# The output projection's contraction in two halves, and one expert chunk loaded between them

**Profiler page.** One profiled execution on the slowest core, in us unless ns is written; L12 is line 12 of the kernel. 1 busy time (PEld: TensorE's weight loads), 2 busy tenths in 40 slices (PEclk: granted clock), 3 DMA queues, 4 the chain that ended last, 5 costly groups with the idle time before them and its releaser, 6 DMA issues.

```text
span 1182.2 us, 14032 instructions
## 1 busy us (share of the span) xinstructions
PE 1104.1 (93%) x5473; PEld 446.0 (38%) x5473; DVE 350.7 (30%) x752; ACT 163.6 (14%) x314; POOL 56.8 (5%) x88
## 2 busy tenths in 40 slices
PE   7999999999999999989898989898989898989896
PEld 3787756643233333322232322232323222222222
DVE  3436267242312212222212121212121212121214
ACT  2332161311010101000100010001000100000003
POOL 3120000210000000000000000000000000000000
PEclk9899999999999999999999999999999999999999
DMA  9891289999999999999999999999999999999994
GB/s 350 334 309 72 77 351 352 344 376 412 429 429 431 429 432 429 432 430 432 429 431 431 431 431 429 432 429 432 429 432 430 431 430 431 430 430 431 428 431 185
DMA packets 47096, 462.18 MB, mean 391 GB/s; under 512 B 6545, under 2 KB 9809, under 8 KB 19146
## 3 DMA queue, kind: packets, MB, share of 16 engines
q1 hardware_dynamic: 40354, 445.24, 89.8%
q0 software_dynamic: 5760, 13.65, 3.3%
q10 hardware_dynamic: 952, 2.88, 0.6%
HBM read 460.82 MB, written 5.78 MB: 395 GB/s over the span
## 4 chain that ended last, share of the span: by engine, by line
PE 56%; DMA 39%; DVE 3%; ACT 1%; issue 1%; SPq 1%; DVEq 0%
PE bank L1499 27%; DMA arena<-in_w_up 17%; DMA ring<-in_w_up 17%; PE bank L1379 6%; PE bank L1523 4%; PE bank L975 3%; DMA arena<-in_w_down 3%; PE bank L952 3%; PE bank L1292 2%; PE bank L870 2%; DMA ring<-in_w_ada 2%; PE bank L1492 2%; PE bank L1048 1%; PE bank L1032 1%; PE bank L1385 1%; PE bank L894 1%
## 5 line engine op out<-in xcount | busy, mean ns | idle before, releaser
L1499 PE MATMUL bank<-arena 128*64 128x512 f32 x1024 | 239.9, 600 | 11.9 <-DMA arena<-in_w_up 11.3
L1499 PE MATMUL bank<-ring,arena 128*64 128x512 f32 x1024 | 240.0, 601 | 11.0 <-DMA ring<-in_w_up 9.8
L1499 PEld LDWEIGHTS bank<-arena 128*64 128x64 f32 x1024 | 67.2, 136 | 164.9 <-issue 149.7
L1499 PEld LDWEIGHTS bank<-ring,arena 128*64 128x64 f32 x1024 | 66.0, 136 | 164.8 <-issue 137.6
L1523 PE MATMUL bank<-arena 128*64 128x512 f32 x512 | 114.8, 596 | 9.2 <-DMA arena<-in_w_down 9.2
L1523 PE MATMUL bank<-ring,arena 128*64 128x512 f32 x512 | 114.6, 596 | 9.0 <-DMA ring<-in_w_down 9.0
L2045 DVE TENSOR_SCALAR arena<-bank 128x256 f32<-128x256 f32 x64 | 24.2, 420 | 275.5 <-PE bank L1499 275.5
L1379 PE MATMUL bank<-arena,mods 128*128 128x512 f32 (+1 forms) x204 | 93.7, 630 | 0.9 <-DVE arena L2072 0.9
L824 ACT ACTIVATE arena<-arena 128x512 f32<-128x512 f32 x32 | 20.2, 630 | 495.0 <-DVE arena L2045 495.0
L2034 DVE TENSOR_TENSOR x<-x,bank 128x512 f32<-128x512 f32 x64 | 44.0, 688 | 145.9 <-PE bank L1379 145.9
L870 PE MATMUL bank<-const,arena 128*128 128x128 f32 (+3 forms) x348 | 50.7, 285 | 20.3 <-DMA ring<-in_w_down 7.6
(11 more groups left out here) (328 smaller groups left out, 795.2 us busy)
## 6 DMA issues: line engine op xcount, KB each, us to landing
ring<-in_w_up SPq DMA_DIRECT2D x64, 2048.0 KB, 34.1
arena<-in_w_up SPq DMA_DIRECT2D x64, 2048.0 KB, 34.3
ring<-in_w_down SPq DMA_DIRECT2D x32, 2048.0 KB, 33.6
arena<-in_w_down SPq DMA_DIRECT2D x31, 2048.0 KB, 33.4
ring<-in_w_ada SPq DMA_DIRECT2D x24, 1024.0 KB, 13.4
ring<-in_w_in SPq DMA_DIRECT2D x4, 2048.0 KB, 14.9
ring<-in_w_in SPq DMA_DIRECT2D x3, 1024.0 KB, 17.3
arena<-in_state_hgrn POOLq DMA_DIRECT2D x8, 256.0 KB, 8.4
```

The source lines that it names most:

```text
L1499: mm = pe.matmul(B[2 * e + c % 2][64 * a:64 * a + 64, :], lhsT=xTe[:, k, 64 * e:64 * e + 64], rhs=big(PER * s + n)[:, r, 512 * c:512 * (c ...
```

**Starting point.**

- time, median of 3: 1183.83 us (1180.34 to 1188.38)
- the profiled execution's own time: 1183.96 us
- its span: 1182.2 us
- TensorE matmul busy: 1104.1 us (93%)
- VectorE busy: 350.7 us (30%)
- ScalarE busy: 163.6 us (14%)
- chain that ended last: PE 56%, DMA 39%, DVE 3%, ACT 1%
- HBM read: 460.82 MB
- granted TensorE clock, mean: 0.993

**Reference program.**

```python
D_MODEL = 1024; SEQ = 256; DEC_BATCH = 8; N_EXPERTS = 32; TOP_K = 4; D_FF = D_MODEL
sh1, sc1, gt1, sh2, sc2, gt2 = split(silu(c) @ w_ada + b_ada, 6)
h = rmsnorm(x, g_mix) * (1.0 + sc1) + sh1
z = h @ w_in                                   # attention and HGRN2 inputs
o_a = rmsnorm(sink_attention(...), g_attn_out) # 512 wide
o_h = rmsnorm(hgrn(...), g_hg_out) * silu(g_h) # 512 wide, new states are outputs
x = x + gt1 * (concatenate([o_a, o_h], axis=-1) @ w_out)
h = rmsnorm(x, g_ffn) * (1.0 + sc2) + sh2
x = x + gt2 * moe_ffn(h, w_router, b_router, w_up, b_up, w_down, b_down)   # top 4 of 32
y = rmsnorm(x, g_final)
```

**Modification.** The contraction of w_out is made in two halves. First all eight tiles over the attention rows (`wa0` to `wa7`), each added to the residual by VectorE in a new function `first_half`; then all eight over the HGRN2 rows (`wo0` to `wo7`) with the old `x1_column`. The two ring places of the attention rows are released at the first product of the second half, and expert chunk 2 is issued there, ahead of chunk 6. Chunk 3 stays where it was. The router's row and the second outer product keep their place behind the second tile, now a half tile; the first sums over tokens move behind the second tile of the second half.

```diff
-                ("wo0", 2), ("modT3", 1), ("wo1", 3), ("ow0", 4), ("ow1", 5), ("ow2", 6), ("ow3", 7), ("cwr", 1), ("wo2", 2), ("rt", 0),
+                ("wa0", 2), ("modT3", 1), ("wa1", 3), ("ow0", 4), ("ow1", 5), ("ow2", 6), ("ow3", 7), ("cwr", 1),
+                ("wa2", 2), ("wa3", 3), ("wa4", 2), ("wa5", 3), ("wa6", 2), ("wa7", 3), ("wo0", 2), ("wo1", 3), ("wo2", 2), ("rt", 0),
...
             for c in (4, 5):
                 expert_chunk(c, 0)
+            sp.wait_ge(chunks_used, PRE - 2)
+            expert_chunk(2, 0)
             sp.wait_ge(sem("states_stored"), 16 * NB)
             expert_chunk(6, 0)
             sp.wait_ge(chunks_used, PRE)
-            for c in (2, 3):
-                expert_chunk(c, 0)
+            expert_chunk(3, 0)
...
-            def project(d):
-                out = take(f"wo{d}")
-                for k in range(KT):
+            def project(half, d):
+
+                name = f"wo{d}" if half else f"wa{d}"
+                out = take(name)
+                for k in range(4 * half, 4 * half + 4):
...
-                                   start=(k == 0), stop=(k == KT - 1))
-                give(mm, f"wo{d}")
+                                   start=(k % 4 == 0), stop=(k % 4 == 3))
+                    if d == 0 and k == 4:
+                        release(mm, 2)
+                give(mm, name)
...
                 if d == 6:
-                    mm.then_inc(chunks_used, 4)
+                    mm.then_inc(chunks_used, 2)
...
-            project(0)
+            project(0, 0)
...
-            project(1)
+            project(0, 1)
             outer(1, ("ow0", "ow1", "ow2", "ow3"))
...
-            token_sums(0)
-            for d in range(2, 6):
-                project(d)
+            for d in range(2, KT):
+                project(0, d)
+            project(1, 0)
+            for d in range(1, 6):
+                project(1, d)
                 token_sums(d - 1)
...
             for d in range(6, KT):
-                project(d)
+                project(1, d)
                 token_sums(d - 1)
...
-            x1_column(0)
-            x1_column(1)
+            def first_half(d):
+                name = f"wa{d}"
+                wait_filled(dve, name)
+                dve.scalar_tensor_tensor(out=xT[:, d, 0:S], in0=bank(name)[:, 0:S], scalar=gt1T[:, d, 0:1], in1=xT[:, d, 0:S],
+                                         op0=ALU.mult, op1=ALU.add)
+                link(dve.tensor_tensor(ctmp[:, d, 0:NB], bank(name)[:, S:NTOK], gt1T[:, d, 1:9], ALU.mult))
+                dve.tensor_tensor(xT[:, d, S:NTOK], xT[:, d, S:NTOK], ctmp[:, d, 0:NB], ALU.add).then_inc(emptied(name), 1)
+
+            first_half(0)
+            first_half(1)
             update_states(1, ("ow0", "ow1", "ow2", "ow3"))
...
             for d in range(2, KT):
+                first_half(d)
+            wait_emptied(dve, "wa7")
+            for d in range(KT):
                 x1_column(d)
```

**Estimate beforehand.** TensorE was taken to bound the kernel until the expert start, expert transfers from about 436 us. Added TensorE time of about 3.5 us less 0.3 us given back: 1183.8 + 3.2 = 1187.0 us, range 1181 to 1191.

**After the run.** Run time stayed within half a per cent, up by 0.22%.

| | |
|---|---|
| time after, median of 20 | 1184.72 us (1182.35 to 1189.31) |
| time before, taken beside it, median of 20 | 1182.23 us (1179.58 to 1188.38) |
| ratio | 1.0022, 95% interval 1.0012 to 1.0032 |
| the profiled execution's own time, its span | 1185.0 us, 1183.2 us |
| TensorE and VectorE busy | 1102.0 us, 356.3 us |

The change makes the kernel slower by 0.0022 x 1182.2 = 2.6 us (1.4 to 3.8 us). The two profiled executions differ by only 1.0 us in span, so single profiles are read here for stretches and not for the total.

A forecast was written before the change was run, and what follows sets the result against it.

The forecast's parts named there:

- Waits for VectorE: TensorE waits 1.9 us more ahead of the turned modulation, then 1.3 us more for the bank of tile 2.
- Second halves: Half tiles over the HGRN2 rows: 1.9 us plus 0.6 us of sums just cover latency, at worst 0.3 us lost on some.
- the products cost more in halves: In w_out the same 64 products stay: 3.83 us per tile of eight, about 1.9 us per half, no extra cost.
- The filled hole moves and pays nothing: Chunk 2 fills the 158 GB/s hole at 221 to 223 us; the steady stream still begins with TensorE's releases.
- the next shortage: Transfer queue short again at 257 to 259 us, 276 GB/s, where chunk 8 and followers wait for TensorE to free places.
- Given back by the early chunk: Less queueing of the moved expert chunk gives back perhaps 0.3 us.
- The other side: Transfers still queued at TensorE's first release at 250 us; the filled hole pays 4.9 us, giving 1179 us; no separate chance given.

**Why the prediction was right.**

The forecast was 1187.0 us from a median of 1183.8 us, 3.2 us or 0.27% more; measured were 1184.7 us and 0.22% (0.12 to 0.32%), and the direction held. Of the 2.3 us between forecast and measurement 1.6 us are the starting point, a median of three runs that more runs put at 1182.2 us. The stated range of 1181 to 1191 us would have held no change as well, so it is the steps and not the range that show whether the mechanism was right. The main cause is TensorE's own way from the output projection to the first expert product: with the clock full it is 3.63 us longer (57.06 against 53.43 us, in the kernel with the two halves and the third expert chunk loaded late). That kernel took 1185.89 us against 1182.51 us, so the halves slow the kernel without the early chunk; and 3.55 us of products added to the kernel before, nothing else changed, took it to 1186.3 us. The end follows because the loads do: in all six profiles chunk 8 is issued 3.9 us behind the first expert product, whenever that comes.

The runs of one kernel spread by 5 to 8 us, and most of the spread follows the run's mean granted clock. A straight line through 83 runs (the kernel before and the four experiments, one slope, a level for each kernel) gives 0.8 us more for every 0.001 less of clock. At equal clock, an estimate by that line, the kernels stand to the kernel before, each within 0.7 us either way, at +3.6 us (two halves, third expert chunk late), +0.2 us (TensorE's two new waits taken out), -0.1 us (2 MB of transfers left out) and +4.5 us (products added). The changed kernel, whose runs are of another series, stands at +3.7 us. So taking the waits out of it wins 3.5 us, and the early chunk gives nothing that shows. The 4.5 us are 1 us more than the products added, which no run explains.

Point by point:

- **Waits for VectorE: 1.9 and 1.3 us forecast, 1.81 and 1.11 us found.** VectorE copies the bank that the turned modulation needs only behind the first state update. With half a tile instead of a whole one in front, TensorE waits 2.15 us there instead of 0.34 us. Then the second state update (4.22 us) stands ahead of the copies of the half tiles, and two alternating banks are not enough: 1.11 us. With the turn moved behind the second half tile and a third bank added, the waits were 0.37 us and none, the stretch was 2.9 us shorter, and the kernel took 1183.2 us, ratio 1.0008 (0.9993 to 1.0024) to the kernel before.
- **Second halves: said to just cover the latency of VectorE and ScalarE, at worst 0.3 us lost.** Nearly. Of the 3.63 us, 3.63 - 1.81 - 1.11 = 0.7 us are small pieces. The first sums waited 0.20 us for ScalarE, and TensorE was busy 0.5 us longer (51.21 against 50.69 us): a half tile that stands alone takes 2.05 us where half of a whole one is 1.92 us. That the products cost more in halves was a term the forecast had at nothing. It is luck that this shortfall and the two waits, each forecast a little too long, cancel: together 3.5 us were forecast and 3.63 us found.
- **The filled hole moves and pays nothing.** Right, but not in the places forecast. The prediction looked for the next shortage at 257 to 259 us, where the changed kernel carried 410 GB/s; it came at 225 to 227 us (45 GB/s) and 239 to 241 us (25 GB/s). The step that was missing: the early chunk shares the transfers with the state stores, which then took 22.7 us instead of the 18.4 us with the chunk late, and the next load waits for them. Over 190 to 276 us the mean rate was 359 GB/s in the changed kernel and 359 GB/s as well with the chunk late: the early chunk did not raise it. From 250 us on the loads go out as TensorE frees places, so the steady stream began as late as TensorE did.
- **Given back by the early chunk: 0.3 us forecast.** Not resolved, and small. One profile each with the chunk early and late has 278.09 and 278.16 us from the first expert product to the landing that TensorE waits for at about 526 us, but profiles differ there by up to 2 us. The ratios to the kernel before, 1.0022 and 1.0033, have overlapping intervals, and at equal clock the two kernels are 0.1 us apart, the early one behind.
- **The other side, 4.9 us faster if the end followed the bytes.** With these 2 MB left out of the kernel before but for 64 columns, it took 1182.2 us against 1182.51 us, a ratio of 1.0004 (0.9987 to 1.0021), where 0.9959 was to be expected.

That nothing is won or lost later is seen in the steady part. Between the transfers that land at about 526 us and 1118 us it is 592.08 us before, 592.19 us after, and 592.06 us with the chunk late. The stream runs at 430 GB/s there. The Trainium skill, page "DMA: Bandwidth & Descriptors", section "Anatomy of one DMA — SWDGE (gpsimd) path", fits the time of a transfer issued by GpSimd as about 2 us fixed plus its bytes at 436 GB/s. The loads here are issued by SyncE, and the 430 GB/s of this trace agree with that rate within 2%. By that rate, an estimate, chunk 2 is 4.8 us, where the trace's rate gives 4.9 us.

One thing stays open. From the first expert product to the landing at about 526 us the one profile of the kernel before shows 279.37 us, all others 277.2 to 278.2 us, also the one in which only eight of TensorE's products were doubled. The granted clock was full there in all of them. The kernel before is also the only one with as little as 276 GB/s at 257 to 259 us; the others have 385 to 434 GB/s. So 1 to 2 us in that stretch differ between executions or by a cause that no run isolated, and they are credited to nothing here.

**What to carry over.**

A hole in the transfers is worth filling only if the queue is not short again before the steady stream begins: find the last shortage and what ends it. Here it was TensorE's release of a place, so TensorE's added time ahead of it counted in full, as far as the intervals tell, and 2 MB of transfers counted for nothing. When a tile is cut in two so that its inputs are freed early, its consumer must empty banks twice as often; look for the long operation in that consumer's order and give the tiles a third bank or move what waits behind it.

**What the hardware showed beside.**

Each of the six profiles has one piece of 3 to 4 us at half clock (1.2 GHz, granted 0.50) somewhere between 183 and 242 us, and it moves. In the changed kernel it follows the 2.15 us wait, from 195 us on, and doubles the second half tile nearly (3.45 against 1.95 us). In the changed kernel with the third expert chunk loaded late the same 2.15 us wait stood there and the clock stayed full; the piece came at 184 to 187 us instead, as in the kernel before at 186 to 189 us, where TensorE had waited 0.31 us shortly ahead. With the two waits taken out it came at 238 to 242 us. So the 1.6 us in the changed kernel's stretch are not a price that comes with the wait each time. The Trainium skill, page "TensorE: Matmul & The Clock Gate", section "Part 1: The HAM clock gate", names the same two levels, 1.2 and 2.4 GHz; the granted 0.50 and 1.00 of the trace agree.

A second piece stands between 28 and 40 us, and its length varies: about 10 us in two of the profiles, 3 to 4 us in the other four. Before, then after:

```profile
30.00:40.00 10.00, 7.91 (x26) 4.92 (x19) 4.95 (x17) 5.62 (x9) 0.00 (x0) 0.55 1.07 414
```

```profile
30.00:40.00 10.00, 7.91 (x34) 5.75 (x27) 6.00 (x19) 6.39 (x9) 0.00 (x0) 0.83 1.05 410
```

The six kernels do the same work up to the first product of w_out, and its start fits the two pieces. It stands at 189.98 us with the short early piece and no other ahead (the changed kernel), at 191.93 us with the long early piece alone (the two waits out), at 191.05 to 191.12 us with the short one and the one at 184 to 188 us (the other three experiments), and at 193.06 us with the long one and the other (the kernel before). So a microsecond or two between two profiles can be clock alone, and stretches are best compared with the granted clock of each beside them.
